# A hybrid RG-LRU and attention layer on eight cores: the order of a load queue and a rearranged output stage

### Which function is being tuned?

```
sh1, sc1, g1, sh2, sc2, g2 = split(silu(c) @ w_mod + b_mod, 6)      # the modulation
h = rms_norm(x, norm1_g) * (1 + sc1) + sh1
xr, xg, q, k, v = split(h @ w_in)
rnn  = gelu(xg) * bidirectional_rglru(conv4(xr))                    # a linear scan over all tokens
attn = windowed_attention(rope(q), rope(k), v, context, sink)
x1 = x + g1 * (concat(rms_norm(rnn, gn_rnn), rms_norm(attn, gn_attn)) @ w_out)
h2 = rms_norm(x1, norm2_g) * (1 + sc2) + sh2
u  = conv3(h2 @ w_up);  gate, val = split(u)
out = rms_norm(x1 + g2 * ((silu(gate) * val) @ w_down), final_g)
```

### What does the change do?

**The queue.** In SP's list for a step `load_mod2(j + 1)` stands first, ahead of `load_unit(j + 2)` and `load_gates`.

**The output stage and the start of the stream.**
- The slot of tile n is shifted by four: tiles 8 and 9 lie in slots 4 and 5, which share no memory with `w_out`, tiles 10 and 11 in slots 0 and 1. The rests of tiles 8, 9 and 10 are made by VectorE: tile 8 ahead of `mean_mix(1)`, tile 9 behind it, tile 10 between x1's mean and its root. GpSimd begins with tile 11, when the last `h2_lo` is done. ScalarE rounds tiles 8 and 9 ahead of the mix's root.
- The ones product of the mix's squares stands behind k = 1 instead of k = 2.
- The roots of the mix, of x1 and of the end are taken as Sqrt on ScalarE and a reciprocal on VectorE ahead of the Newton step, instead of Ln and Exp.
- VectorE adds the squares of x1 for tiles 0 to 5 only; tiles 6 and 7 go into the last ones product by themselves, so that it is three products.
- The shift of `h2` is done by ScalarE (Identity with a bias); VectorE scales, waits for the shift, and masks the edges.

```diff
@@ tables @@
-LO_BY = [None if k == "out" else "pool" if k in "gv" else "dve" for k, n in STREAM]
+FIRST_POOL = OUTS + 3
+LO_BY = [None if k == "out" else "pool" if k in "gv" and i >= FIRST_POOL else "dve" for i, (k, n) in enumerate(STREAM)]
 def cut_at(n):
-    return (n - OUTS) % CUT_RING
+    return (n - OUTS + EARLY) % CUT_RING
@@ sync @@
                 for j in range(UNITS):
+                    load_mod2(j + 1)
                     if j + 2 < UNITS:
                         load_unit(j + 2)
                     for p in STEP_PASSES[j]:
                         if p + GATE_RING < N_PASS:
                             load_gates(p + GATE_RING)
-                    load_mod2(j + 1)
@@ gpsimd, stream_lo @@
-                    if n < OUTS + EARLY:
-                        pool.wait_ge(s_used, n - EARLY + 1)
+                    if n == FIRST_POOL:
+                        pool.wait_ge(s_h2lo, KD)
@@ scalar @@
-                logarithm_table()
                 for t in range(RT):
                     act.wait_ge(s_rnn, t + 1)
                     act.activation(xg[:, t], i_ring[0][:, t], ACT.Copy, scale=col("gn", t)).then_inc(s_mn, 1)
                     act.activation(mix_sq[:, t], i_ring[0][:, t], ACT.Square).then_inc(s_msq, 1)
+                for n in range(OUTS, OUTS + 2):
+                    stream_hi(n)
                 act.wait_ge(s_mms, 2)
-                estimate_rstd(rst[:], rst_v[:], s_mrt, 1)
-                for n in range(OUTS, OUTS + EARLY):
+                act.activation(rst[:], rst_v[:], ACT.Sqrt).then_inc(s_mrt, 1)
+                for n in range(OUTS + 2, OUTS + EARLY):
                     stream_hi(n)
...
                 act.wait_ge(s_x1ms, 1)
-                estimate_rstd(rst[:], rst_v[:], s_x1rt, 0)
+                act.activation(rst[:], rst_v[:], ACT.Sqrt).then_inc(s_x1rt, 1)
                 for n in range(12, 13):
                     stream_hi(n)
-                for kt in range(KD):
-                    act.wait_ge(s_h2, kt + 1)
-                    act.activation(h2_hi[:, kt], sq1[:, kt], ACT.Copy).then_inc(s_h2hi, 1)
+                for i in range(KD + 1):
+                    if i < KD:
+                        act.wait_ge(s_h2, i + 1)
+                        act.activation(sq1[:, i], sq1[:, i], ACT.Identity, bias=mod2[:, KD + i:KD + i + 1]).then_inc(s_h2sh, 1)
+                    if i >= 1:
+                        kt = i - 1
+                        act.wait_ge(s_edge, kt + 1)
+                        act.activation(h2_hi[:, kt], sq1[:, kt], ACT.Copy).then_inc(s_h2hi, 1)
...
-                logarithm_table()
+                root_table()
...
-                estimate_rstd(rst[:, 0:OWN], rst_v[:, 0:OWN], s_x2rt, 0)
+                act.activation(rst[:, 0:OWN], rst_v[:, 0:OWN], ACT.Sqrt).then_inc(s_x2rt, 1)
@@ tensor @@
-                    if k == 2:
+                    if k == 1:
                         pe.wait_ge(s_half, 5)
                         square_sums(psum[:, 4, 0:EXT], 2, s_msum)
...
                 pe.wait_ge(s_x1add, 1)
-                pe.matmul(psum[:, 0, 0:EXT], ones[:], ssm[:], start=True, stop=True).then_inc(s_x1sum, 1)
+                pe.matmul(psum[:, 0, 0:EXT], ones[:], ssm[:], start=True, stop=False)
+                for m in (KD - 2, KD - 1):
+                    pe.wait_ge(s_x1sq, m + 1)
+                    mm = pe.matmul(psum[:, 0, 0:EXT], ones[:], sq1[:, m], start=False, stop=(m == KD - 1))
+                mm.then_inc(s_x1sum, 1)
@@ vector @@
                 attention_half(7)
+                stream_lo(OUTS)
                 mean_mix(1)
-                dve.wait_ge(s_mrt, 3)
-                v.did(rstd(rst[:], rst_v[:], rst_t[:], rooted=False))
+                stream_lo(OUTS + 1)
+                dve.wait_ge(s_mrt, 2)
+                v.did(rstd(rst[:], rst_v[:], rst_t[:]))
...
-                            if m < KD - 1:
+                            if m < KD - 3:
                                 added = v.did(s)
                             else:
                                 s.then_inc(s_x1add, 1)
...
                     dve.wait_ge(sums, 1)
                     dve.tensor_scalar(rst_v[:, 0:n], psum[:, bank, 0:n], 1.0 / D, EPS, ALU.mult, ALU.add).then_inc(mean_square, 1)
-                    dve.wait_ge(root, 2)
-                    v.did(rstd(rst[:, 0:n], rst_v[:, 0:n], rst_t[:, 0:n], rooted=False))
+                    if n == EXT:
+                        stream_lo(OUTS + 2)
+                    dve.wait_ge(root, 1)
+                    v.did(rstd(rst[:, 0:n], rst_v[:, 0:n], rst_t[:, 0:n]))
...
                 h2 = sq1
-                for i in range(KD + 4):
+                for i in range(KD + 5):
                     if i < KD:
-                        scaled[i] = v.did(dve.scalar_tensor_tensor(h2[:, i], x1[:, i], aff2[:, i:i + 1], rst[:], ALU.mult, ALU.mult))
-                    if 0 <= i - 1 < KD:
-                        kt = i - 1
-                        v.settle(scaled[kt])
-                        shifted[kt] = v.did(dve.tensor_scalar(h2[:, kt], h2[:, kt], mod2[:, KD + kt:KD + kt + 1], None, ALU.add))
+                        dve.scalar_tensor_tensor(h2[:, i], x1[:, i], aff2[:, i:i + 1], rst[:], ALU.mult, ALU.mult).then_inc(s_h2, 1)
                     if 0 <= i - 2 < KD:
-                        v.settle(shifted[i - 2])
-                        edges = h2[:, i - 2, ::EXT - 1]
-                        dve.tensor_tensor(edges, edges, col("edge", 0, 2), ALU.mult).then_inc(s_h2, 1)
+                        kt = i - 2
+                        dve.wait_ge(s_h2sh, kt + 1)
+                        edges = h2[:, kt, ::EXT - 1]
+                        dve.tensor_tensor(edges, edges, col("edge", 0, 2), ALU.mult).then_inc(s_edge, 1)
```

29 lines of the change are left out of this document (13 added, 16 removed).

### What does the profiler show before the change?

The page is one execution under the profiler, slowest core; times in us unless marked ns, Lnnn a source line. Parts: engine busy times, 40 slices in busy tenths (PEclk is TensorE's granted clock), DMA queues, the critical chain, the costliest instruction groups (busy, mean ns, idle before and its releaser), DMA issues.

```text
span 686.7 us, 9812 instructions; the slowest of 8 cores (672.7 to 686.7 us)
## 1 busy us (share of the span) xinstructions
PE 547.0 (80%) x3810; PEld 483.8 (70%) x3810; DVE 475.4 (69%) x863; ACT 355.4 (52%) x564; POOL 156.9 (23%) x73
## 2 busy tenths in 40 slices
PE   2667999759899639485595998744899999999993
PEld 1217999747788428284573886633899999999992
DVE  2499299486747972949678598797456666666664
ACT  3526663644559481835628368344555555555533
POOL 0060361530001000000000000050645555555510
PEclk9966999979999958897887999985899999999998
DMA  8997585860007151505314359030456655655501
GB/s 254 343 331 245 173 208 150 196 214 1 1 1 246 31 172 43 214 5 210 153 63 165 118 190 352 4 123 1 130 178 185 184 184 183 185 185 185 184 1 61
DMA packets 24974, 103.93 MB, mean 151 GB/s; under 512 B 2528, under 2 KB 6624, under 8 KB 21856
## 3 DMA queue, kind: packets, MB, share of 16 engines
q1 hardware_dynamic: 22912, 95.97, 42.8%
q10 hardware_dynamic: 2016, 7.34, 3.9%
HBM read 99.09 MB, written 1.05 MB: 146 GB/s over the span
## 4 chain that ended last, share of the span: by engine, by line
PE 55%; DVE 24%; DMA 10%; ACT 8%; issue 2%; SPq 0%; POOL 0%; DVEq 0%; ACTq 0%
PE psum L1126 18%; PE psum L1139 9%; PE psum L1004 9%; DMA wmod_rest<-in_w_mod 7%; PE psum L896 4%; PE psum L1035 3%; PE psum L1015 3%; DMA x_own<-in_x_own 3%; PE psum L982 2%; PE psum L961 2%; DVE x_own L1190 2%; DVE gated_input L1451 1%; DVE xc L1327 1%; PE psum L924 1%; DVE x L1639 1%
## 5 line engine op out<-in xcount | busy, mean ns | idle before, releaser
L546 POOL TENSOR_TENSOR stream_lo<-stream_raw,stream_hi 128x1024 fp32r<-128x1024 f32 x44 | 106.3, 2439 | 335.6 <-ACT stream_hi L795 335.6
L1126 PE MATMUL psum<-h_hi,stream_hi 128*128 128x258 f32 x352 | 101.8, 289 | 8.0 <-DVE h_lo L1678 7.9
L1126 PE MATMUL psum<-h_lo,stream_hi 128*128 128x258 f32 x352 | 100.8, 286 | 0.0
L1126 PE MATMUL psum<-h_hi,stream_lo 128*128 128x258 f32 x352 | 100.7, 286 | 0.0
L1695 DVE TENSOR_TENSOR act<-silu_gate,conv_val 128x256 f32<-128x256 f32 x22 | 43.5, 1975 | 53.9 <-ACT silu_gate L838 53.8
L1126 PEld LDWEIGHTS psum<-h_hi,stream_hi 128*128 128x128 f32 x352 | 67.8, 193 | 9.6 <-issue 8.6
L795 ACT ACTIVATE stream_hi<-stream_raw 128x1024 fp32r<-128x1024 f32 x66 | 67.1, 1051 | 11.8 <-PE psum L1139 11.3
L1126 PEld LDWEIGHTS psum<-h_lo,stream_hi 128*128 128x128 f32 x352 | 68.3, 194 | 0.0
L1126 PEld LDWEIGHTS psum<-h_hi,stream_lo 128*128 128x128 f32 x352 | 67.8, 193 | 0.0
L1004 PE MATMUL psum<-x_unit_hi,wxr_hi 128*128 128x256 f32 x224 | 65.8, 294 | 0.0
L1004 PE MATMUL psum<-x_unit_lo,wxr_hi 128*128 128x256 f32 x224 | 64.5, 288 | 0.0
(11 more groups left out here) (297 smaller groups left out, 1429.1 us busy)
## 6 DMA issues: line engine op xcount, KB each, us to landing
stream_raw<-in_stream SPq DMA_DIRECT2D x66, 512.0 KB, 4.2
wmod_rest<-in_w_mod SPq DMA_DIRECT2D x8, 2048.0 KB, 8.9
win_raw<-in_w_in SPq DMA_DIRECT2D x14, 512.0 KB, 6.9
x_tokens<-in_x_tokens ACTq DMA_DIRECT2D x14, 512.0 KB, 6.2
x_unit<-in_x_units SPq DMA_DIRECT2D x7, 1024.0 KB, 10.6
wmod<-in_w_mod SPq DMA_DIRECT2D x3, 2048.0 KB, 28.1
gate_w<-in_gates SPq DMA_DIRECT2D x11, 512.0 KB, 4.9
x_own<-in_x_own SPq DMA_DIRECT2D x4, 1046.0 KB, 12.7
```

The lines of the kernel that those rows point to most:

```text
L546: nc.gpsimd.tensor_tensor(s_lo[c][:], s_raw[raw_at(n)][:], s_hi[c][:].bitcast(F32), ALU.subtract).then_inc(s_slo["pool"], 1)
L1126: mm = pe.matmul(psum[:, bank, 0:EXT], w_part[c][:, kt, :], x_part[:, kt, :], start=(kt == 0 and w_part is s_hi and x_part is h2_hi), stop ...
```

### How long did it take before?

| | |
|---|---|
| times of three runs | 688.43, 693.86 and 697.42 us; median 693.86 us |
| the profiled execution | 688.55 us; its span on the slowest core (core 0) 686.7 us |
| spans of the cores | 672.7 to 686.7 us |
| busy on core 0 | TensorE 547.0 us (80%), VectorE 475.4 (69%), ScalarE 355.4 (52%), GpSimd 156.9 (23%) |
| DMA | 103.93 MB, 151 GB/s on average |

### What was expected?

TensorE's 45.1 us of chunk waits bounded the recurrence, VectorE next. Core 7's 685.5 us less 35.3 (recurrence) and 9.4 (output stage), plus 1.85, made 642.6; half the run spread made 645, range 637 to 660.

### Did it help?

Faster: a run takes 6.2% less time than it did.

The changed kernel takes 651.35 us, the median of four runs (648.79 to 653.04), beside 695.64 us for the kernel before. The ratio is 0.938, with a 95% interval of 0.927 to 0.950. The forecast was 645 us, with a range of 637 to 660. In some runs the cores of one die ran at a lower clock throughout; such runs are left out of every ratio here.

The account below looks back on a forecast made before the run.

Parts of the forecast that it names:

- The chunk is in time: Recurrence: issued first in SP's queue, the chunk lands before TensorE needs it, removing waits of 45.1 us in total.
- VectorE as the next bound: Recurrence: with chunks early, VectorE sets the pace; step 0 to step 6 takes 131.4 us, a gain of 37.6.
- Steps 0 and 1: Start of the recurrence: removing TensorE's 10.88 us wait ahead of step 1 leaves VectorE waiting 1.8 us there.
- so they don't hold it: Output stage: recurrent products end at 453.55, VectorE's last group reaches that point at about 453.6, so no wait.
- The mean of the mix: Output stage: moving the ones product ahead of one group of products brings this mean 1.8 us earlier.
- Mean to h2: Output stage: additions gain 6.9 us, sums of squares 1.0; ones products cost 0.5, the two roots 0.9 each.
- The term of 6.9 us for the additions: Output stage, x1: two pairs of additions take 0.75 us instead of 4.17 and 4.26 without GpSimd's splits beside them.
- The shift on ScalarE: The h2 stage: moving the shift off VectorE gains 2.0 us, with ends of 2.8 and -1.
- The FFN steps unchanged: FFN: its steps keep their length, the stage staying 182.3 us; a longer FFN would show the prediction wrong.
- The slowest core: Whole kernel: core 7 becomes the last, ending at 640.8 us, with core 0 at 639.7.
- The median: Whole kernel: 645 us, from 642.6 for the profiled execution plus half of its 5.3 us distance to the median.
- hand-overs eat part of it: Rival, recurrence and shift: hand-overs cost 2 us for each of five steps, clock falls in pauses; 652 to 663 us, chance 0.2.

Follow-up runs that it names:

- The chunk between unit and gates: Changed kernel with the modulation chunk load moved behind the unit load, still ahead of the gate loads: 649.13 us.
- the two loaded kernels: Changed kernel with, in steps 1 to 5, two more first-tap passes on VectorE (672.89 us) or 24 repeated projection products on TensorE (661.88 us).
- the splits back: Changed kernel with the splits of stream tiles 8 to 11 put back on GpSimd: 652.58 us.

### Why was the prediction right, and where not?

- **The chunk is in time: right.** No wait for it is left. The chunk between unit and gates shows that it was the gate loads' wait.
- **VectorE as the next bound: right**, shown for steps 2 to 4 by the two loaded kernels. Steps 2 to 5 were forecast at 26.8, 21.9, 20.7 and 15.9 us and take 26.69, 21.83, 20.68 and 15.87: lengths read from VectorE's own busy stretches hold to 0.1 us once its waits are gone.
- **Steps 0 and 1: the size was off.** Step 1 was to begin 26.0 us behind step 0, with TensorE 1.8 late; it begins 23.7 behind, and VectorE does not wait. The forecast kept TensorE's work as the rows had it behind a wait: the chunk at 3.64 us, which takes 1.92 without the wait, and the first products of the projection 0.21 us apart (from 261.5 to 263.8 in the kernel before, at a granted clock of 0.50), which are now 0.12 apart from the first. Step 1 is 1.1 us shorter too on core 3; in the kernel before VectorE waited 0.84 us for the gates in it (at 278.63), and the forecast left this in. Together this is 3.5 us more gain on core 3, 2.5 on core 7.
- **The output stage: the additions and the chain right, one step wrong.** The step that failed is "so they don't hold it": the recurrent products do hold x1's third and fourth group, for 2.3 us on core 3 and 2.1 on core 7. They were costed at 0.222 us from the row at 444.67, and at the granted clock of 0.81 they take 0.268; the forecast had the ends of the two within 0.05 us of each other, so it had no room for this. The mean of the mix was to come 1.8 us earlier and does so by 1.3 on core 3 and 2.4 on core 7. Mean to h2 was to lose 5.6 us (6.9 + 1.0 - 0.5 - 0.9 - 0.9) and loses 3.6 on core 3. There the additions give 6.9 and the sums 1.1; the roots cost 0.6 twice (3.27 from mean to Newton step, for 2.64), the ones products 0.65, and the waits that the forecast put at nothing 2.3. Where the products take 10.62 us the stage reaches the forecast.
- **The term of 6.9 us for the additions** holds in the rows (4.17 and 4.26 became 0.76 twice). With the splits back only 3.1 us return, since only one pair lies beside them there.
- **The shift on ScalarE: right on these cores**, about 2 us from h2 to the first activation product (core 3 from 19.6 to 17.6, core 7 from 19.4 to 17.1). As the mean of the eight cores it is 1.4, since four of them had 18.5 before.
- **"The FFN steps unchanged": wrong on die 0.** This is the largest miss, 9 us on the slowest core, and a longer FFN is what the prediction itself named as a sign that it is wrong. No instruction was added, yet the products come at 101.84/764 = 0.133 us in place of 0.119 for the first 103 us of the stage. The forecast read the FFN's length from an execution with a granted clock of 0.99 and took that clock for granted. The cores of die 1, whose FFN is free of it, end at 636 to 639 us, ahead of the forecast's 640.8.
- **The slowest core: wrong.** Core 7 was to become the last; it ends first of all eight, and core 3 is the last. Which die has the 0.81 in the FFN decides this, and no row of the kernel before could tell it.
- **The median: in part luck.** Errors of both signs met: 3.5 us more gain in the recurrence on core 3, 2.5 less in the output stage, 9 lost in the FFN. The forecast also had 2.4 us added to its working for the spread of the runs, which no row of the working stands for. The 651.35 lies 0.65 us under the upper end of the forecast's own band (637 to 652), and two of the four runs, 653.02 and 653.04, lie above it.
- **The ratio of the queue's part alone is that of the whole change** (0.939 twice, for 0.938 and 0.943). This does not make the output stage's part worth nothing: its stages are shorter by 4.1 and 1.4 us in the mean, and by more where the clock is higher. The sets differ. The queue's part was run where the kernel before takes 703 and 710 us. The kernel before was not profiled in these two sets, but in the one with 703.94, on the chip of the second, its FFN takes 191.6 to 193.2 us, so the slow FFN is on both sides of that ratio. Where the whole change was run, only the changed kernel's profiles have it. The two kernels were not run in one set.
- **Whether the change brings the 0.81 on is open.** For it: in the first set (695.64 us for the kernel before) and in the one with 689.76, every core of the five kernels profiled with the early chunk has it, for 98 to 121 us at a stretch, in the recurrence or in the FFN. The kernel before has none in the first profile, with an FFN at 0.99 in the earlier trace rows, and its spans are 671 to 689 us in five of its seven runs in the second of these sets. Against it: in the other two of these seven a pair of cores has a mean clock of 0.86 to 0.87, where the rest have 0.90 to 0.92, and ends as late as 696 and 700 us; in the three other sets every kernel profiled is slow in the FFN, with the sparse recurrence too, though there on most cores in several short stretches and not in one; and in one run of the changed kernel cores 2 and 3 end at 634.2 and 631.4 us with a mean clock of 0.93 and 0.94. Neither part was run alone in a set of the first kind.

The rival "hand-overs eat part of it" gave 652 to 663 us, near the result, but its mechanism is not what happened: the shift gained, the steps lost nothing between the engines, and the clock that cost the time is the 0.81 in unbroken products, not a fall in pauses of TensorE.

### What carries over to other kernels?

In a queue of loads the wait of one entry is the wait of all behind it: look at what stands ahead of the late load and when that is released, before thinking of bandwidth. Read the gain from the engine that is next, step by step, and put the pieces that were slow behind a wait at the duration of the rows without one. A stretch bound by TensorE is as long as its clock lets it be: count products per microsecond in the stretch, on a core of each die, since the busy share is 100% at either pace.

### What did the runs show of the hardware?

- A granted clock of 0.81 over some 160 us (core 3 from 385 to 545, core 7 from 258 to 418, with falls to 0.50 behind pauses), on pairs or fours of cores and not always at the same place, with a product every 0.133 us for 0.119; in the recurrence it cost about 1 us, in the FFN 9 to 11, by which engine sets the stage. In the set with 710.41 us die 0 has an FFN of 198 to 200 us, with a mean clock of 0.83 on core 0 in the queue's part alone.
- The same kernel before took 689.76, 702.59, 703.94 and 710.41 us in four sets of runs, of which those with 689.76 and 710.41 bear the same chip number, and its FFN 180.8 to 182.3 us in the first profile and 191.6 to 193.2 in the other.
- Two VectorE additions beside GpSimd's splits take 4.42 us for 0.76, while VectorE's own split beside one of GpSimd's (430.18 in the changed kernel, 1.22 us) is not slowed; there it is GpSimd's that takes longer, 3.22 us, where two in a row without that neighbour take 4.72 (437.21). The forecast counted nothing for this place, and VectorE lost nothing.
